# Own tokens before low tokens in the first key slabs, and VectorE instead of GpSimd for the first sums of squares

## The diff under test

The loads bring all eight tiles X, then all eight of XLOW. ScalarE and VectorE first do XH, the square and XL of all own tiles, then LH, the square and LL of all low tiles, with semaphores of their own (lh, ll, sqlow, sqslow). VectorE, not GpSimd, adds up the squares, the own part after each XL and the low part after each LL. TensorE does the own pieces of the two key slabs first and the low pieces behind them; the PSUM pairs and the copies out of them follow that order.

```diff
@@ -84,9 +84,9 @@
 
         self.users, self.last, self.turn = {}, [None] * 4, 0
         self.count = {"evac": 0, "aevac": 0}
-        for m in range(2):
-            self.use(("kA", m, 0), "aevac")
-            self.use(("kA", m, 1), "aevac")
+        for part in (1, 0):
+            for m in range(2):
+                self.use(("kA", m, part), "aevac")
         for m in range(2):
             self.use(("vA", m, 0), "aevac")
             self.use(("vA", m, 1), "aevac")
...
@@ -437,10 +437,11 @@
                 if k == 1:
                     raw(1)
                 sp.dma_start(X[:, k, :], t["xq"][k]).then_inc(xin[k], 16)
+            for k in range(KT):
                 if k >= 4:
 
-                    sp.wait_ge(S["xl"], k - 3)
-                    sp.wait_ge(S["sq"], k - 3)
+                    sp.wait_ge(S["ll"], k - 3)
+                    sp.wait_ge(S["sqlow"], k - 3)
                 sp.dma_start(XLOW[:, k % 4, :], t["xlow"][k]).then_inc(xlow[k], 16)
             raw(2)
             sp.dma_start(IDN[:], t["ident"]).then_inc(S["const"], 16)
...
@@ -500,12 +501,10 @@
             nc.gpsimd.memset(EPSB[:], EPS).then_inc(S["pad"], 1)
             nc.gpsimd.memset(ONES[:], 1.0).then_inc(S["pad"], 1)
             nc.gpsimd.memset(QS[:], 0.0).then_inc(S["zero"], 1)
-            for k in range(KT):
-                accumulate(0, k, SQS[:], SQ[:, k % 2, :])
             pool.wait_ge(S["rb"], 2)
             for m in range(2):
 
-                wait_user(pool, ("kA", m, 1))
+                wait_user(pool, ("kA", m, 0))
                 for a, b in ((0, LOW), (LOW + NZ, XW)):
                     ins = nc.gpsimd.tensor_tensor(KA[:, m, a:b], KA[:, m, a:b], RB[:, a:b], ALU.mult)
                 ins.then_inc(S["kv"], 1)
...
@@ -679,33 +678,48 @@
                 if k == 1:
                     hi(1)
                 act.wait_ge(xin[k], 16)
-                act.wait_ge(xlow[k], 16)
-                nc.scalar.activation(LH[:, k, :], XLOW[:, k % 4, :], ACT.Copy, scale=gain(0, k))
                 nc.scalar.activation(XH[:, k, :], X[:, k, :], ACT.Copy, scale=gain(0, k)).then_inc(S["xh"], 1)
                 square_free(0, k)
-                nc.scalar.activation(SQ[:, k % 2, 0:LOW], XLOW[:, k % 4, :], ACT.Square)
                 nc.scalar.activation(SQ[:, k % 2, LOW:XW], X[:, k, :], ACT.Square).then_inc(S["sq"], 1)
-
-            def keys_a(name, m, out):
-
-                s, a = first[name] + m, LOW + NZ
-                act.wait_ge(S["low"], s + 1)
+            for k in range(KT):
+                act.wait_ge(xlow[k], 16)
+                nc.scalar.activation(LH[:, k, :], XLOW[:, k % 4, :], ACT.Copy, scale=gain(0, k)).then_inc(S["lh"], 1)
+                if k >= 2:
+                    act.wait_ge(S["sqslow"], k - 1)
+                nc.scalar.activation(SQ[:, k % 2, 0:LOW], XLOW[:, k % 4, :], ACT.Square).then_inc(S["sqlow"], 1)
+
+            def low_keys(name, m, out):
                 nc.scalar.copy(out[:, m, 0:LOW], PS[:, 2 * PLAN.pair((name, m, 0)), 0:LOW]).then_inc(S["aevac"], 1)
-                act.wait_ge(S["slab"], s + 1)
-                nc.scalar.copy(two(out[:, m, a:XW]), pair_ps((name, m, 1), LOWQ)).then_inc(S["aevac"], 1)
-
+
+            def own_keys(name, m, out):
+                nc.scalar.copy(two(out[:, m, LOW + NZ:XW]), pair_ps((name, m, 1), LOWQ)).then_inc(S["aevac"], 1)
+
+            def values_a(m):
+
+                act.wait_ge(S["low"], m + 1)
+                low_keys("vA", m, VTA)
+                act.wait_ge(S["slab"], first["vA"] + m + 1)
+                own_keys("vA", m, VTA)
+
+            pre(0)
             act.wait_ge(S["pad"], 2)
             for m in range(2):
-                pre(m)
-                keys_a("kA", m, KA)
+                act.wait_ge(S["kown"], m + 1)
+                own_keys("kA", m, KA)
+            for m in range(2):
+                act.wait_ge(S["slab"], first["kA"] + m + 1)
+                low_keys("kA", m, KA)
+                if m == 0:
+                    pre(1)
             pre(2)
 
             act.wait_ge(S["sqs"], KT)
-            keys_a("vA", 0, VTA)
+            act.wait_ge(S["sqslow"], KT)
+            values_a(0)
             root(0, 0, RB[:, 0:LOW], PS[:, 2 * PLAN.pair(("sums", 0, 0)), 0:LOW])
             root(0, 1, two(RBQ), pair_ps(("sums", 0, 1)))
             pre(3)
-            keys_a("vA", 1, VTA)
+            values_a(1)
             pre(first["qA"])
             for i in range(3):
 
...
@@ -943,13 +957,27 @@
                 wait_user(dve, key)
                 nc.vector.reciprocal(x, x).then_inc(S["rb"], 1)
 
+            def add_square(k, a, b, squared, added):
+
+                total, square = SQS[:, a:b], SQ[:, k % 2, a:b]
+                dve.wait_ge(S[squared], k + 1)
+                if k == 0:
+                    nc.vector.tensor_copy(total, square).then_inc(S[added], 1)
+                else:
+                    dve.wait_ge(S[added], k)
+                    nc.vector.tensor_tensor(total, total, square, ALU.add).then_inc(S[added], 1)
+
             low_part(dve, nc.vector, 0, "wlD")
             for k in range(KT):
                 if k == 1:
                     low_part(dve, nc.vector, 1, "wlD")
-                dve.wait_ge(S["xh"], k + 1)
-                nc.vector.scalar_tensor_tensor(LL[:, k, :], XLOW[:, k % 4, :], gain(0, k), LH[:, k, :].bitcast(F32), ALU.mult, ALU.subtract)
                 rest(0, k, 0)
+                add_square(k, LOW, XW, "sq", "sqs")
+            for k in range(KT):
+                dve.wait_ge(S["lh"], k + 1)
+                nc.vector.scalar_tensor_tensor(LL[:, k, :], XLOW[:, k % 4, :], gain(0, k), LH[:, k, :].bitcast(F32),
+                                               ALU.mult, ALU.subtract).then_inc(S["ll"], 1)
+                add_square(k, 0, LOW, "sqlow", "sqslow")
             for m in range(3):
                 pre(m)
             invert(0, RB[:, 0:LOW], ("sums", 0, 0))
...
@@ -1287,6 +1315,8 @@
             def sums(n, key, x, chunks):
 
                 pe.wait_ge(S["sqs"], KT * (n + 1))
+                if n == 0:
+                    pe.wait_ge(S["sqslow"], KT)
                 pair_free(key)
                 for c, (a, width) in enumerate(chunks):
                     ins = mm(PS[:, 2 * PLAN.pair(key) + c, 0:width], ONES[:], x[:, a:a + width], start=True, stop=True)
...
@@ -1303,10 +1333,15 @@
                 for m in range(2):
                     if not 0 <= k - m < KT:
                         continue
-                    low = dense(first["kA"] + m, ("kA", m, 0), ((0, LOW),), LH, LL, split_ready(0), (k - m,))
-                    ins = dense(first["kA"] + m, ("kA", m, 1), CCH, XH, XL, None, (k - m,))
+                    ins = dense(first["kA"] + m, ("kA", m, 1), CCH, XH, XL, split_ready(0), (k - m,))
                     if k - m == KT - 1:
-                        low.then_inc(S["low"], 1)
+                        ins.then_inc(S["kown"], 1)
+            for k in range(KT + 1):
+                for m in range(2):
+                    if not 0 <= k - m < KT:
+                        continue
+                    ins = dense(first["kA"] + m, ("kA", m, 0), ((0, LOW),), LH, LL, lambda x: pe.wait_ge(S["ll"], x + 1), (k - m,))
+                    if k - m == KT - 1:
                         ins.then_inc(S["slab"], 1)
             for m in range(2):
                 dense(first["vA"] + m, ("vA", m, 0), ((0, LOW),), LH, LL).then_inc(S["low"], 1)
```

More of the change, by code:

```diff
@@ L333, in program @@
         names = """raw0 raw1 raw2 raw3 raw4 raw5 raw6 raw7 wh wlD wlP slab evac aevac gain const tabs cache taken
-            xh xl sq sqs sums rb kv low pad nsink zero
+            xh xl lh ll sq sqs sqlow sqslow kown sums rb kv low pad nsink zero
             a_nsk a_score a_ttr a_exp a_rec a_norm a_last a_tr a_ptd a_pta a_pv ao_hi ao_lo
```

## What the kernel has to compute

```python
def rms_norm(x, g):
    xf = x.astype(jnp.float32)
    y = xf * lax.rsqrt(jnp.mean(xf * xf, axis=-1, keepdims=True) + EPS)
    return y.astype(x.dtype) * g

def qkv_a(h, w_qkv):
    n, t = h.shape[:2]
    q, k, v = jnp.split(h @ w_qkv, [A_Q_W, A_Q_W + A_KV_W], axis=-1)
    ...

        hp = rms_norm(xp, g_attn[l])
        qp, kp, vp = qkv_a(hp, w_qkv_a[l])
```

## Baseline

| what | value |
|---|---|
| time, median of 3 runs | 1088.61 us (1085.27 to 1088.91) |
| profiled execution, span of the slowest core | 1084.7 us (cores 1078.8 to 1084.7) |
| TensorE (PE) busy | 1031.1 us, 95% |
| VectorE (DVE), ScalarE (ACT), GpSimd (POOL) busy | 547.3, 396.5, 279.5 us |
| GpSimd's seven adds of squares (L493) in the first norm | begin at 14.52 us, 21.82 us in all |
| TensorE busy from 12 to 34 us | 13.78 of 22 us |
| TensorE busy from 47 to 81 us | 34.00 of 34 us |

### Its profile

The page is one execution under the profiler, slowest core; times in us unless marked ns, Lnnn a source line. Parts: engine busy times, 40 slices in busy tenths (PEclk is TensorE's granted clock), DMA queues, the critical chain, the costliest instruction groups (busy, mean ns, idle before and its releaser), DMA issues.

```text
span 1084.7 us, 17279 instructions; the slowest of 8 cores (1078.8 to 1084.7 us)
## 1 busy us (share of the span) xinstructions
PE 1031.1 (95%) x7237; PEld 983.0 (91%) x7237; DVE 547.3 (50%) x764; ACT 396.5 (37%) x674; POOL 279.5 (26%) x232
## 2 busy tenths in 40 slices
PE   4899999999999999999999999999999898999896
PEld 3798787789999999999999999999999587999796
DVE  6665666654443342233342333344426524888864
ACT  7325545443322221122211222233216334766562
POOL 5332233202111100011100011124208422655562
PEclk9899999999999999999999999999999998999988
DMA  6511010112276222222223222222959101677760
GB/s 205 175 55 31 21 40 21 40 40 78 69 160 150 78 78 79 78 61 76 69 68 94 65 75 74 68 74 78 280 179 263 59 1 49 190 231 233 219 207 26
DMA packets 33759, 112.16 MB, mean 103 GB/s; under 512 B 4450, under 2 KB 5986, under 8 KB 33394
## 3 DMA queue, kind: packets, MB, share of 16 engines
q1 hardware_dynamic: 33298, 108.13, 33.9%
q0 software_dynamic: 384, 2.93, 0.8%
HBM read 107.42 MB, written 8.03 MB: 106 GB/s over the span
## 4 chain that ended last, share of the span: by engine, by line
PE 70%; DVE 14%; ACT 7%; issue 6%; POOL 3%; DMA 0%; DVEq 0%; SPq 0%; ACTq 0%; POOLq 0%
PE PS L1283 58%; PE PS L1466 3%; DVE SA L1006 3%; ACT SA L726 3%; DVE T L1238 2%; PE PS L1467 1%; PE PS L1574 1%; DVE SA L999 1%; ACT WH L653 1%; DVE T L1154 1%; ACT WMORE L653 1%; POOL QB L594 1%; DVE XL L939 1%; PE PS L1523 1%; DVE LL L951 1%
## 5 line engine op out<-in xcount | busy, mean ns | idle before, releaser
L390 DVE TENSOR_TENSOR WL<-RAW,WH 128x1024 fp32r<-128x1024 f32 (+1 forms) x124 | 173.1, 1398 | 133.1 <-ACT WH L653 132.9
L1283 PE MATMUL PS<-XH,WH 128*128 128x324 f32 (+1 forms) x1024 | 235.9, 312 | 0.0
L1283 PE MATMUL PS<-XH,WL 128*128 128x324 f32 (+1 forms) x1024 | 234.1, 310 | 0.0
L1283 PE MATMUL PS<-XL,WH 128*128 128x324 f32 (+1 forms) x1024 | 234.0, 310 | 0.0
L653 ACT CAST WH<-RAW 128x1024 fp32r<-128x1024 f32 (+1 forms) x137 | 139.9, 1022 | 129.9 <-PE PS L1283 123.9
L1283 PEld LDWEIGHTS PS<-XH,WH 128*128 128x128 f32 x1024 | 173.9, 189 | 10.0 <-issue 7.6
L1283 PEld LDWEIGHTS PS<-XH,WL 128*128 128x128 f32 x1024 | 172.5, 189 | 0.0
L1283 PEld LDWEIGHTS PS<-XL,WH 128*128 128x128 f32 x1024 | 171.9, 189 | 0.0
L534 POOL TENSOR_TENSOR GS<-GS,RB 128x648 f32<-128x648 f32 x22 | 34.9, 1585 | 379.2 <-ACT GS L778 379.2
L1283 PE MATMUL PS<-HH,WL 128*128 128x324 f32 x352 | 80.8, 311 | 0.0
L1283 PE MATMUL PS<-HL,WH 128*128 128x324 f32 x352 | 80.8, 311 | 0.0
(11 more groups left out here) (222 smaller groups left out, 1763.7 us busy)
## 6 DMA issues: line engine op xcount, KB each, us to landing
RAW<-in_w_gu SPq DMA_DIRECT2D x88, 512.0 KB, 3.8
RAW<-in_w_dn SPq DMA_DIRECT2D x32, 448.0 KB, 3.8
RAW<-in_w_dn SPq DMA_DIRECT2D x16, 512.0 KB, 4.0
RAW<-in_w_qB SPq DMA_DIRECT2D x12, 512.0 KB, 9.2
RAW<-in_w_qA SPq DMA_DIRECT2D x8, 512.0 KB, 3.8
RAW<-in_w_oA SPq DMA_DIRECT2D x8, 512.0 KB, 3.6
X<-in_xq SPq DMA_DIRECT2D x8, 324.0 KB, 7.6
XLOW<-in_xlow SPq DMA_DIRECT2D x8, 256.0 KB, 6.3
```

The source lines that it names most:

```text
L390: engine.tensor_tensor(lo[:, 0:nk * P], raw_slot(s), hi[:, 0:nk * P].bitcast(F32), ALU.subtract).then_inc(S[sem], 1)
L1283: ins = mm(PS[:, b + c, 0:width], w[:, k * P:(k + 1) * P], x[:, k, a:a + width], start=(k == 0 and n == 0), stop=(k == nk - 1 and n == 2))
```

## Expected

TensorE was taken to bound the kernel after the key slabs and to wait for VectorE in them. Ending these at 37 instead of 49.3 us gave 1088.6 - 12.3 = 1076.3; forecast 1076.5 us, 8 in 10 between 1072.0 and 1081.5.

## Timing with the edit

The edit saved 1.2% of the run time.

The changed kernel takes 1075.01 us (median; 1088.18 us before, measured beside it), a ratio of 0.9881 with a 95% interval of 0.9856 to 0.9906: 13.2 us less, with an interval of about 10 to 16 us. One of the four runs of the changed kernel, and three of those behind the experiments, took 1118 to 1197 us with one die at a lower clock; the ratios leave them out, and the changed kernel's median without that run is 1074.73 us.

The account below looks back on a forecast made before the run.

Parts of the forecast that it names:

- VectorE's rests, stretched by GpSimd, bounded the key slabs: In the key slabs TensorE waits for VectorE, whose XL takes 3.27 us during GpSimd's adds against 0.89 us before.
- the adds would be cheap on VectorE: On VectorE, one add for each rest: about 0.75 us for an add of XL's width, about 0.8 us for XL.
- The price of 1.15 us per 1024 elements: Rate taken from the first row of VectorE's profile, used to price XL and its add on VectorE.
- The end of the key slabs: On TensorE, own pieces end near 26 us and unbroken low pieces, 16 x 0.7 = 11 us, at 37 instead of 49.3.
- two terms of that sum: On TensorE in the key slabs: a start at about 10.5 us, and the slow pace until about 18 us.
- the last loads of low tiles start early enough: Loads for the key slabs: the last low ones start at 23.5 to 27.5 us, which was called early enough.
- the 12.3 us won in the key slabs would stay to the end of the kernel: Behind the key slabs, sums, roots and value slabs move with their end: 1088.6 - 12.3 = 1076.3 us.
- The wait of 3.18 us: In the old kernel's key slabs, TensorE stands still 3.18 us before getting the sixth contraction tile at 33.89 us.
- The stated danger: In the key slabs, 32 slow pieces, 44 us from 10.5, end at 54 us, 1094 us in all; slower: 0.02.

## Afterwards

### Why the prediction was right, and what it left out

The main cause: before the change GpSimd's adds of the squares made VectorE's rests (XL of the own tokens, LL of the low ones: what is left of a factor behind its rounded high part) three to four times as long while they ran, and TensorE, which needs the rests, waited 8.2 us for them behind its first matmul, against 0.6 us after the change. With the adds moved to VectorE and nothing else changed, the kernel took 1076.54 us (ratio 0.9893, interval 0.9858 to 0.9929), close to the 1075.01 us of the whole change; with the whole change and seven useless adds given back to GpSimd it took 1093.45 us (ratio 1.0044, interval 1.0021 to 1.0066).

- That VectorE's rests, stretched by GpSimd, bounded the key slabs: right. XL took 3.27 us beside the adds and 0.89 us without them; in the changed kernel all eight take 0.89 us. The Trainium skill states the reason in "SBUF — State Buffer", section "Who interferes with whom": a VectorE instruction with two SBUF inputs and a GpSimd instruction that reads SBUF contend for a port that the two engines share, and that port is an exclusive lock. The traces agree: the seven useless adds lengthened exactly seven instructions of VectorE, each by about 2.4 us. That only GpSimd's reads matter, and not its writes, no run here shows.
- That the adds would be cheap on VectorE, about 0.75 us behind an XL of 0.8 us: right; the own ones start 0.75 us ahead of the next XL (13.85 and 14.59 us). VectorE's busy time even fell, from 547.3 to 543.3 us, since the busy time before held the waits: the seven stretched rests took 15.9 us more than short ones would have, and the sixteen added instructions take 11.6 us. The price of 1.15 us per 1024 elements from which the prediction worked was not what its row shows, 1.23 us; 1.14 us is the distance from that instruction's start to the next one's in the changed kernel (9.56 to 10.70 us), which is what counts in a chain.
- The end of the key slabs (the first two blocks of products, first the own pieces and then the low ones) at 37 us instead of 49.3: right, 37.41 us, in part by luck, as two terms of that sum missed and nearly cancelled. TensorE began at 11.73 us and not at 10.5, of which 1.05 us is the first weight slab, which landed that much later on the core shown after than on the core shown before; but it was at the slow pace only until 17.6 us, 5.9 us and not 7.5. So the own pieces ended at 26.5 us, where 26 was expected, and the low ones took 10.9 us, where 11 was expected.
- That the last loads of low tiles start early enough: not quite. ScalarE waited 1.81 and 0.92 us for low tiles, and VectorE behind it 0.70 and 0.55 us. It cost TensorE nothing, as LL still ran ahead of the products.
- That the 12.3 us won in the key slabs would stay to the end of the kernel: right. The first queries come 12.3 us earlier (median of the cores), the spans are 11.8 us shorter, the measured gain is 13.2 us with an interval of about 10 to 16 us.
- The wait of 3.18 us that the prediction read in the kernel before, ended at 33.89 us: it was ahead of the fifth contraction tile and not of the sixth, as the first matmuls of the tiles start at 11.56, 15.02, 21.32, 27.61 and 33.89 us. No term of the sum hangs on that count.
- The stated danger, that VectorE's longer chain would leave all 32 pieces at TensorE's slow pace: did not come, since TensorE waited only once, for 0.61 us, once it had started.

What the prediction left out is that the two parts overlap. It took the change as one sum and did not say what each part was worth. The order alone, with the adds still on GpSimd, took 1080.52 us (ratio 0.9916, interval 0.9885 to 0.9947): about half of the gain or more, without removing the contention. The trace of that kernel shows how: each rest still loses a turn to an add, but XL and LL now come one to an add of half the width, 2.1 us instead of 3.2, and TensorE needs only one rest, not two, before it can go on; its waits behind the first matmul were 2.5 us instead of 8.2, and from 16.8 us on it kept its quick pace. The new order also splits each add in two, an own and a low one, so this run does not show how much of the 7.1 us is the sequence and how much the shorter adds. The gains do not add up: 7.1 us for the order alone, 11.1 us for the adds alone (both against 1087.65 us), 13.2 us for both (against 1088.18 us). How much the order still brings once the adds are moved, 1.9 us by the end of the key slabs and 0.6 us by the median spans, is not settled by the timings.

### What to carry to other kernels

When an instruction's mean hides two populations (0.89 and 3.27 us for one shape), look at what the other engines run in the long ones before anything else; work that looks free on an idle engine can cost the busy one a whole instruction each time. Price a move to the "loaded" engine with the short duration, not the stretched one. Where contention cannot be removed, an order in which the consumer needs fewer of the stretched results before it can go on hides much of it.

### What the runs showed of the hardware

VectorE and GpSimd did not share time in proportion to their work: they took turns, instruction by instruction. Beside adds of 1160 columns every rest but the first of seven (2.23 us) took about 3.2 us, whether it had 512 columns (3.18 us) or 648 (3.27 us); beside adds of 648 columns the median XL took 2.20 us. ScalarE's instructions on the same tiles did not change: XH took 0.82 us beside GpSimd's adds and 0.82 us without them.
